# Rates on GpSimd, chunk sums inside the value stage, the key norm as a factor on the scores, 39 slots for the weight stream

## Chip, cores, metric

One Trainium2 chip; the same program runs on 8 cores, each on its own 64 of the 512 positions, with no exchange between cores. The metric is the device time of the slowest core, in microseconds (us).

## What is computed

One layer of a hybrid trunk: stick-breaking attention and a diagonal complex state-space scan (S5) read one normalised input, their gated sum is added to the stream, then comes a convolutional feed-forward part.

```python
xn = rmsnorm(h, norm1_g); proj = xn @ w_in            # q, k, v, u, gates
q = rmsnorm(q, q_norm_g); k = rmsnorm(k, k_norm_g)    # per head of 64
attn = stick_breaking_attention(q, k, v)
# A[t,s] = sigmoid(z_ts) * prod_{s<j<t} (1 - sigmoid(z_tj)), z = q.k / 8
y = s5_ssm(u, ...)                                    # x_t = a x_{t-1} + B u_t; y = Re(C x) + D u
g = gelu(y); ssm = g * sigmoid(g @ w_glu + b_glu)
h = h + (sigmoid(gate_a) * (attn @ w_attn_proj) + sigmoid(gate_s) * (ssm @ w_ssm_proj)) @ w_o
up = causal_dwconv3(rmsnorm(h, norm2_g) @ w_up)
h = h + (silu(up_gate) * up_val) @ w_down
```

Widths: model 1024, attention 4 heads of 64, state-space 512 channels in 32 groups of 16 with 64 states each, feed-forward 2816.

## The kernel before, in words

Each core needs keys, values and state inputs of all positions up to its own, at most 530 columns (`L`), and everything else only for a window of 66 (`W`: its 64 and two more for the convolution). All data is transposed: features on the 128 partitions, positions along the columns. There is no scheduler; each of the engines TensorE (PE), VectorE (DVE), ScalarE (ACT), GpSimd (POOL) and SyncE (SP) runs its list in the written order and waits on named semaphores.

**Front.** For the state input, keys and values, x and the weights are split in a high and a low part and multiplied three times. x and `w_u` come in 8 pieces (k = 0 to 7); for each, ScalarE makes the high parts and the square (`x_high`), VectorE the low parts (`x_low`), GpSimd adds the squares (`square_sum`, semaphore `acc_set`). Between pieces VectorE works out the rates of the 2048 states (`rates`, 128x16 elements each step, `th_set`), ScalarE their sines and magnitudes (`trig_a`), and after the last square GpSimd takes their powers 1 to 7 (`pw`). From the sum of squares comes the per-position norm `rb` (`nv`, ScalarE's Ln and Exp, VectorE's Newton step, semaphore `rb_set`). Angle tables for windows (`sinw`, `cosw`) and chunks (`w_im`, `w_re`) are made by ScalarE (`turns`, `table`) and VectorE (`less_whole`); `w_dec` holds the decay of chunks.

**State input.** `u_s` goes to DRAM and comes back in chunks of 8 positions as `uc` (`u_turn`). GpSimd builds four input maps `g_in` (`input_map`, `g_set`), TensorE turns each in two halves (`turn_map`, 8 in all) into bank 7, ScalarE copies them out (`win_out`, `win_set`), and TensorE multiplies them with `uc` (`chunk_inputs`, 4 in all, `st_ps`). VectorE adds these chunk sums, each times its power, to a start state (`into_window`, `st_read`). The window's own input is `window_inputs` (`bu_ps`); then come `turned_back`, the scan, and a turning on GpSimd.

**Keys and queries.** VectorE multiplies the keys by `rb` and, through mean, Ln, Exp and a Newton step over 128x530, by their own norm (`kss_ps` to `kn_set`); queries likewise (`qn_set`). The scores of five key tiles go to PSUM banks 0 to 4 (`z_ps`), and softplus, suffix sums, exponent and the product with v follow (`z_ln`, `soft_set`, `suf_ps`, `prob_set`, `av_ps`).

**The weight stream.** All other weights are 100 units of 512 KB, `raw`, asked for by SP in the order in which TensorE uses them: q 0 and 1, gates and the attention output up to 19, GLU 20 and 21, state-space output 22 to 25, W_o 26 to 33, and from 34 on the feed-forward units (two up and one down in turn). They land in 37 slots, laid over buffers of the front as these fall free; SP waits for the event that frees the first slot of a group: for the values' last tile before unit 19 (`v_ps`), `z_ps` before 34, `av_ps` before 36, and `st_read` and `bu_ps` of all four parts before 42. Otherwise it waits for `used`, TensorE's count of spent units. From unit 24 on it also waits until the unit four places back has landed, from 71 on three back. TensorE takes a unit of up or gate weights as 16 products of 66 columns (`tile_unit`).

Of the kernel before, what the change touches and what calls it, by code (L numbers as in the profile page):

```python
# [22 lines left out]
ALU = mybir.AluOpType  # L23
# [10 lines left out]
T8 = 8  # L34
# [37 lines left out]
KSS_CUTS = ((0, 0, 400, 1, 0), (0, 400, L, 2, 0), (1, 0, 370, 2, L - 400), (1, 370, L, 3, 0))  # L72

# [13 lines left out]
U_Q, U_ATT, U_GLU, U_SSM, U_WO, U_UP = 0, 11, 20, 22, 26, 34  # L87
U_GATE = (*range(2, 11), *range(13, 20))
# [17 lines left out]
EARLY, U_SLOTS, K_SLOTS, V_SLOTS = 7, 8, 4, 5  # L106
FIRST = EARLY + U_SLOTS + K_SLOTS + V_SLOTS
U_TURN = EARLY + 4
FLIGHT, FLIGHT_UP = 4, 3
AT_SCORES, AT_VALUES, AT_STATES = 34, 36, 42  # L110
OPENED = {AT_SCORES: 2, AT_VALUES: 3, AT_STATES: 8}
SLOTS = FIRST + sum(OPENED.values())


def slot_table():

    slot, before, turn, new, oldest = [], [], [], 0, 0
    fresh = [i < FIRST or any(a <= i < a + n for a, n in OPENED.items()) for i in range(UNITS)]
# [17 lines left out]
GATE_BANKS = (5, 6, 2, 3)  # L136
# [6 lines left out]
def build_program():  # L143
# [16 lines left out]
    with ctx:  # L160
# [27 lines left out]
        ecol = sb("ecol", [P, 2])  # L188
        halfpi = sb("halfpi", [P, 1])
# [11 lines left out]
        g_tmp = sb("g_tmp", [P, RP * T8 * GH])  # L201

        def slots(first, count):
# [3 lines left out]
        EARLY_SLOT, U_SLOT, K_SLOT, V_SLOT, X_SLOT = 0, EARLY, EARLY + U_SLOTS, EARLY + U_SLOTS + K_SLOTS, FIRST - 1  # L207
        KT_SLOT, Q_SLOT, AW_SLOT, VAL_SLOT, IN_SLOT, BT_SLOT, UC_SLOT, TAB_SLOT = (
            FIRST, FIRST + 1, FIRST + 2, FIRST + 4, FIRST + 5, FIRST + 9, FIRST + 11, FIRST + 12)
# [38 lines left out]
        for n, first in (("k", K_SLOT), ("v", V_SLOT)):  # L248
# [7 lines left out]
                 [("bt", [P, KS, 2, P]), ("u_m", [P, RP, KS, W]), ("mod", [P, 2, 2, RP, W]), ("gates", [P, 16, W]),  # L256
                  ("att", [P, 2, W]), ("yg", [P, KS, W]), ("ssm", [P, KS, W]),
                  ("glu", [P, KS, W]), ("craw", [P, 2, PAIRS, GH]), ("cpad", [P, 2, PAIRS, 2 * GH]),
                  ("turn", [P, 2, RP, W]), *slots(X_SLOT, 1)], slots(BT_SLOT, 2))
        at.update(m)  # L260
        raw = [at[f"raw{i}"] for i in range(SLOTS)]
        xraw, x2, bt, mod, u_m, gates, att, yg, ssm, glu, craw, cpad, turn = (m[n] for n in (
            "xraw", "x2", "bt", "mod", "u_m", "gates", "att", "yg", "ssm", "glu", "craw", "cpad",
            "turn"))
# [19 lines left out]
        q_set, qsq_set, ksq_set, kss_ps, kss_v, kr_a, kn_set, qn_set = (sem(n) for n in (  # L284
            "q_set", "qsq_set", "ksq_set", "kss_ps", "kss_v", "kr_a", "kn_set", "qn_set"))
        gate_set = sem("gate_set")
# [3 lines left out]
        z_ps, z_ln, soft_set, later_set, suf_ps, prob_set, av_ps, at_set = (sem(n) for n in (  # L290
            "z_ps", "z_ln", "soft_set", "later_set", "suf_ps", "prob_set", "av_ps", "at_set"))
# [12 lines left out]
        w_dec = red[:].rearrange("p a b r c -> p (a b r c)").rearrange("p (r c) -> p r c", c=NC)  # L304
# [32 lines left out]
        def _(sp):  # L337
# [6 lines left out]
            for i in range(UNITS):  # L344
# [16 lines left out]
                if i == EARLY + U_SLOTS + K_SLOTS:  # L361

                    sp.wait_ge(v_ps, KT)
                    sp.dma_start(bt[:], bt_d).then_inc(bt_in, 16)
                    sp.dma_start(craw[:], c_d).then_inc(c_in, 16)
                if i == AT_SCORES:

                    sp.wait_ge(z_ps, 1)
                if i == AT_VALUES:

                    sp.wait_ge(av_ps, 1)
                if i == AT_STATES:

                    sp.wait_ge(st_read, KS)
                    sp.wait_ge(bu_ps, KS)
# [3 lines left out]
                if i >= FIRST:  # L379

                    ahead = i - (FLIGHT if i < U_UP + SLOTS else FLIGHT_UP)
# [9 lines left out]
        def _(pool):  # L391
            link = linker(pool, pool_link)
            link(pool.memset(negones[:], -1.0))
            link(pool.memset(ecol[:], 1.0 / P))
            link(pool.memset(halfpi[:], np.pi / 2))
# [25 lines left out]
            for k in range(KD):  # L421
                square_sum(k)


# [987 lines left out]
```

## Time and profile before

| | us |
|---|---|
| median of 3 runs | 240.65 (240.44 to 246.21) |
| profiled execution, its own time | 242.1 |
| span of its slowest core (core 0) | 240.5 |
| spans of the 8 cores | 235.2 to 240.5 |
| busy on core 0: PE, PE weight loads, DVE, ACT, POOL | 202.1, 175.2, 142.9, 99.9, 82.9 |
| bytes moved by DMA on core 0 | 63.35 MB, mean 263 GB/s |

The span runs from the core's first to its last instruction; 1.6 us of the execution's own time lie around it. All rows below are of core 0. Busy times overlap each other, so they do not add up.

### The profile page before, as it was taken

How to read it: one execution, taken by the hardware profiler on the slowest of the kernel's cores; microseconds unless marked ns; L12 is line 12 of the kernel's file. 1: busy time of each engine (PE TensorE's matmuls, PEld its weight loads, DVE VectorE, ACT ScalarE, POOL GpSimd, SP SyncE). 2: the span in 40 equal slices, each digit the busy share in tenths (PEclk: the TensorE clock that was granted, in tenths of full speed). 3: DMA queues.
4: the chain of work that ended last, by engine and by line, in shares of the span. 5: the costliest groups of instructions: out<-in, count | busy, mean ns of one | idle time of the engine just before them, and what ended most of it. 6: DMA issues, size and time to landing. Idle time of an engine off the chain costs nothing.

```text
span 240.5 us, 8622 instructions; the slowest of 8 cores (235.2 to 240.5 us)
## 1 busy us (share of the span) xinstructions
PE 202.1 (84%) x3384; PEld 175.2 (73%) x3384; DVE 142.9 (59%) x324; ACT 99.9 (42%) x220; POOL 82.9 (34%) x98
## 2 busy tenths in 40 slices
PE   6868999999989753899899899486999999977583
PEld 6757999999889752788686478476888877765330
DVE  0598986997399981898989320246255544534221
ACT  2793849269849027631313400164234333323110
POOL 1265277889898878426460000000000000000000
PEclk9795999999999997699999999997999999999967
DMA  6999994969996999996928999999988888989841
GB/s 145 251 326 320 302 347 164 245 266 157 280 315 200 279 283 345 314 307 156 279 100 217 326 314 318 322 322 333 311 274 307 260 258 275 286 268 282 279 161 44
DMA packets 19495, 63.35 MB, mean 263 GB/s; under 512 B 2304, under 2 KB 3456, under 8 KB 19200
## 3 DMA queue, kind: packets, MB, share of 16 engines
q1 hardware_dynamic: 18880, 62.02, 83.4%
q10 hardware_dynamic: 576, 0.79, 1.3%
q8 instruction: 27, 0.44, 0.8%
q14 instruction: 12, 0.10, 0.2%
HBM read 61.59 MB, written 1.21 MB: 261 GB/s over the span
## 4 chain that ended last, share of the span: by engine, by line
DMA 47%; PE 27%; DVE 9%; issue 8%; ACT 7%; SPq 1%; DVEq 0%; ACTq 0%
DMA raw<-w_stream 44%; PE ps L1082 6%; PE ps L1020 5%; DMA wur<-w_u 3%; PE ps L1144 2%; PE ps L1066 2%; PE ps L1178 2%; PE ps L1300 2%; DVE u_s L798 2%; PE ps L1053 1%; PE ps L1227 1%; PE ps L1184 1%; PE ps L1213 1%; DVE sinw L757 1%; DVE sm L723 1%
## 5 line engine op out<-in xcount | busy, mean ns | idle before, releaser
L1082 PEld LDWEIGHTS ps<-z,raw 128*64 128x64 f32 x1408 | 48.8, 138 | 20.6 <-issue 19.3
L1082 PE MATMUL ps<-z,raw 128*64 128x66 f32 x1408 | 49.2, 223 | 10.8 <-issue 5.8
L683 ACT ACTIVATE cv<-ut,cols 128x64 f32<-128x64 f32 x44 | 17.0, 433 | 32.5 <-DVE ut L977 32.3
L1300 PE MATMUL ps<-raw,act 128*64 128x512 f32 x88 | 27.5, 664 | 1.0 <-DMA raw<-w_stream 0.9
L1020 PE MATMUL ps<-x,wuh 128*128 128x264 f32 (+1 forms) x128 | 22.3, 318 | 5.0 <-DVE x L710 3.4
L986 DVE SCALAR_TENSOR_TENSOR cv<-ut,cols,cv 128x64 f32<-128x64 f32 x88 | 21.2, 281 | 6.2 <-ACT cv L683 5.1
L1020 PEld LDWEIGHTS ps<-x,wuh 128*128 128x128 f32 x128 | 19.8, 219 | 6.0 <-issue 6.0
L977 DVE TENSOR_TENSOR ut<-ps,nv 128x132 f32<-128x132 f32 x22 | 6.5, 295 | 26.5 <-PE ps L1082 26.3
L1082 PE MATMUL ps<-xw,raw 128*64 128x66 f32 x576 | 19.1, 223 | 2.9 <-issue 2.9
L1082 PEld LDWEIGHTS ps<-xw,raw 128*64 128x64 f32 x576 | 17.8, 137 | 4.5 <-issue 4.4
L1144 PE MATMUL ps<-vh,x 128*128 128x256 f32 x80 | 15.4, 285 | 0.0
L1144 PEld LDWEIGHTS ps<-vh,x 128*128 128x128 f32 x80 | 12.6, 188 | 0.1
L710 DVE SCALAR_TENSOR_TENSOR x<-xraw,cols,x 128x530 fp32r<-128x530 f32 x8 | 10.1, 1264 | 3.6 <-ACT sq L521 2.6
L419 POOL TENSOR_TENSOR acc<-acc,sq 128x530 f32<-128x530 f32 x6 | 8.9, 1484 | 9.1 <-ACT sq L521 8.8
L1020 PE MATMUL ps<-x,wul 128*128 128x264 f32 x64 | 12.0, 316 | 0.1
L401 POOL TENSOR_TENSOR g_tmp<-pw,braw 128x512 f32<-128x512 f32 x8 | 11.5, 1437 | 1.1
L401 POOL TENSOR_TENSOR g_in<-g_in,g_tmp 128x512 f32<-128x512 f32 x8 | 11.4, 1431 | 1.1
L687 ACT ACTIVATE cv<-cv 128x64 f32<-128x64 f32 x22 | 5.6, 256 | 14.9 <-DVE cv L986 14.9
L1144 PE MATMUL ps<-vl,x 128*128 128x256 f32 x40 | 11.2, 281 | 0.0
L1006 PE MATMUL ps<-x,kh 128*128 128x264 f32 x64 | 10.6, 288 | 0.0
L1092 PEld LDWEIGHTS ps<-mixed,raw 128*64 128x64 f32 x256 | 7.8, 137 | 3.8 <-issue 3.8
L1092 PE MATMUL ps<-mixed,raw 128*64 128x66 f32 x256 | 8.3, 223 | 2.7 <-issue 2.6
(226 smaller groups left out, 389.1 us busy)
## 6 DMA issues: line engine op xcount, KB each, us to landing
raw<-w_stream SPq DMA_DIRECT2D x100, 512.0 KB, 6.7
xraw<-x_seq SPq DMA_DIRECT2D x8, 265.0 KB, 8.6
wur<-w_u SPq DMA_DIRECT2D x8, 256.0 KB, 9.1
kr<-w_kv SPq DMA_DIRECT2D x1, 1024.0 KB, 14.4
vr<-w_kv SPq DMA_DIRECT2D x1, 1024.0 KB, 16.8
u_turn<-u_s SPq DMA_DIRECT2D x1, 928.0 KB, 7.7
uc<-u_turn SPq DMA_DIRECT2D x8, 116.0 KB, 4.0
bt<-scan_bt SPq DMA_DIRECT2D x1, 512.0 KB, 5.1
```

The lines of the kernel that those rows point to most:

```text
L401: link(pool.tensor_tensor(o, a, b, op))
L419: pool.tensor_tensor(acc[:], acc[:], sq[k % 2][:], ALU.add).then_inc(acc_set, 1)
L683: act.activation(cv[f % 2][:, part], ut[f % 2][:, part, 0:OWN], ACT.Identity, bias=cols[:, C_CB + t:C_CB + t + 1], scale=cols[:, C_CW + t: ...
L710: dve.scalar_tensor_tensor(x2[:, k, 1, :], xraw[:, k, 1, :], cols[:, C_G1 + k:C_G1 + k + 1], x2[:, k, 0, :].bitcast(F32), ALU.mult, ALU.su ...
L977: dve.tensor_tensor(ut[f % 2][:], up_bank(f)[:, 0:2 * TW].rearrange("p (m q) -> p m q", q=TW)[:, :, 0:W], rate2, ALU.mult).then_inc(ut_set, 1)
L986: dve.scalar_tensor_tensor(cv[f % 2][:, part], ut[f % 2][:, part, tap:tap + OWN], cols[:, t:t + 1], cv[f % 2][:, part], ALU.mult, ALU.add)\
L1006: ins = pe.matmul(o, w_, x_, start=start and i == 0, stop=stop and i == 2)
L1020: ins[m_] = pe.matmul(ps[:, 2 * m_ + half, 0:c1 - c0], w_[:, k, m_ * P:(m_ + 1) * P], x_, start=k == 0 and i == 0, stop=k == KD - 1 and i ...
L1082: ins = pe.matmul(out[part], w_[:, k, part], x[:, k, :], start=k == 0, stop=k == KD - 1)
L1092: ins = pe.matmul(ps[part, banks + bank, i * TW:i * TW + W], w_[:, k, m_ * P + part.start:m_ * P + part.stop], x_, start=first and k == 0 ...
L1144: ins = pe.matmul(o, x2[:, k, a, tok], b[:, k, :], start=k == 0 and n == 0, stop=k == KD - 1 and n == 2)
L1300: ins = pe.matmul(ps[PARTS[half], DOWN_BANK, :], hidden[:, k, :], w_[:, half * D // 2:(half + 1) * D // 2], start=False, stop=k == KF - 1, ...
```

## The change

The order of the stream becomes q, 16 gates (2 to 17), attention output 18 and 19, the rest as before. There are 39 slots. Four things move: the rates and their powers go to GpSimd, from the first transfer on; all `turn_map` and `chunk_inputs` go between the value tiles; the keys are no longer normalised before the scores, but one factor for each key and head (`kmean`, 128x20) multiplies the scores, which TensorE then adds back into PSUM through the identity; and gates are multiplied after or beside the scores, 8 of them in the unused columns of the score banks, with one Sigmoid for all 16.

```diff
-EARLY, U_SLOTS, K_SLOTS, V_SLOTS = 7, 8, 4, 5
+EARLY, U_SLOTS, K_SLOTS, V_SLOTS = 7, 8, 4, 7
-AT_SCORES, AT_VALUES, AT_STATES = 34, 36, 42
-OPENED = {AT_SCORES: 2, AT_VALUES: 3, AT_STATES: 8}
+AT_V, AT_CHUNKS, AT_SCORES, AT_VALUES, AT_STATES = 21, 28, 33, 45, 48
+OPENED = {0: EARLY + U_SLOTS + K_SLOTS, AT_V: V_SLOTS, AT_SCORES: 2, AT_CHUNKS: 5, AT_VALUES: 3, AT_STATES: 3}
...
+                if i == AT_CHUNKS:
+
+                    sp.wait_ge(st_ps, KS)
...
-                if k == 6:
                     act.wait_ge(th_set, 1)
...
+            act.wait_ge(const_in, 16)
+            turns(0)
 
             for i in range(4):
                 n, half = i // 2, slice(i % 2 * KD // 2, (i % 2 + 1) * KD // 2)
...
+            gates_out(0)
+
+            act.wait_ge(z_ps, 2)
             zs = ps[:, 0:KT, 0:HW]
-            link(act.activation(aw[:], zs, ACT.Abs))
+            act.activation(aw[:], zs, ACT.Abs).then_inc(z_ln, 1)
...
+            dve.wait_ge(z_ps, 1)
+            shape = [P, KT, HEADS, W]
+            dve.tensor_tensor(aw[:].rearrange("p k (h q) -> p k h q", h=HEADS),
+                              ps[:, 0:KT, 0:HW].rearrange("p k (h q) -> p k h q", h=HEADS),
+                              kmean[:, 0].rearrange("p (k h) -> p k h", h=HEADS).unsqueeze(3).broadcast_to(shape),
+                              ALU.mult).then_inc(zs_set, 1)
...
+            dve.wait_ge(z_ln, 2)
+            dve.wait_ge(used, U_GATE + 10)
             dve.scalar_tensor_tensor(aw[:], ps[:, 0:KT, 0:HW], 0.0, aw[:], ALU.max, ALU.add).then_inc(soft_set, 1)
```

TensorE's list after the front reads now (one name for each helper):

```python
keys(0); value_rates(); q_tiles(); turn_map(0); turn_map(1); keys(1); q_means()
values(0); k_means(); turn_map(2); turn_map(3); chunk_inputs(0)
values(1); values(2); turn_map(4); turn_map(5); chunk_inputs(1)
values(3); turn_map(6); turn_map(7); chunk_inputs(2)
values(4); chunk_inputs(3); gate_units(0, 0, 2); window_inputs(0)
# scores; then, after zs_set, the scaled scores and the masks through the identity
window_inputs(1); gate_units(0, 2, 2)          # after z_ln 1:
gates_beside(4, 4); window_inputs(2); gates_beside(8, 2)
# after soft_set: sums inside the tiles
gates_beside(10, 2)
# after later_set: sums over later tiles
window_inputs(3)                                # then the product with v, and
gate_units(12)                                  # attention output, y
```

On GpSimd, early in the program, this stood in a row before (`sm` holds the small columns of the states, `acc` the sum of squares, `pw` the powers):

```order
L398 MEMSET q 128x264 [waits pool_link]
L416 TENSOR_TENSOR acc<-sq 128x530 [waits pool_link,sq_set]
L419 TENSOR_TENSOR acc<-acc,sq 128x530 [waits sq_set,acc_set] x6
L401 TENSOR_TENSOR sm<-sm 128x16 [waits trig_a]
L427 TENSOR_SCALAR sm<-sm 128x16 [waits pool_link]
L401 TENSOR_TENSOR pw<-sm 128x16 [waits pool_link] x2
```

and this stands there now:

```order
L403 MEMSET q 128x264 [waits pool_link]
L427 TENSOR_SCALAR sm<-sm 128x16 [waits pool_link,step_a]
L406 TENSOR_TENSOR sm<-sm 128x16 [waits pool_link] x2
L427 TENSOR_SCALAR sm<-sm 128x16 [waits pool_link] x3
L406 TENSOR_TENSOR sm<-sm 128x16 [waits pool_link]
L427 TENSOR_SCALAR sm<-sm 128x16 [waits pool_link]
L406 TENSOR_TENSOR sm<-sm 128x16 [waits pool_link]
L427 TENSOR_SCALAR sm<-sm 128x16 [waits pool_link]
L406 TENSOR_TENSOR sm<-sm 128x16 [waits pool_link]
L438 TENSOR_SCALAR sm<-sm 128x16 [waits pool_link]
L421 TENSOR_TENSOR acc<-sq 128x530 [waits sq_set]
L424 TENSOR_TENSOR acc<-acc,sq 128x530 [waits sq_set,acc_set] x3
```

Rate steps stand ahead of the first sum of squares, and only three further sums ahead of the wait for ScalarE's sines.

On TensorE, at the end of the last value tile, this followed before (`vh` and `x` are the values' product, `uc,g_in` a chunk sum, `xw,raw` a gate unit, `q,kT` the scores):

```order
L1144 MATMUL ps<-vh,x 128x256
L1066 MATMUL ps<-uc,g_in 64x58 [waits win_set,u_in]
L1066 MATMUL ps<-uc,g_in 64x58 x15
L1082 MATMUL ps<-xw,raw 64x66 [waits v_set,raw_in2]
L1082 MATMUL ps<-xw,raw 64x66 x15
```

and now (`u_m,bt` are the window's inputs):

```order
L1176 MATMUL ps<-vh,x 128x256
L1086 MATMUL ps<-uc,g_in 64x58 [waits win_set,st_read]
L1086 MATMUL ps<-uc,g_in 64x58 x15
L1102 MATMUL ps<-xw,raw 64x66 [waits raw_in2]
L1102 MATMUL ps<-xw,raw 64x66 x15
L1102 MATMUL ps<-xw,raw 64x66 [waits raw_in3]
L1102 MATMUL ps<-xw,raw 64x66 x15
L1189 MATMUL ps<-u_m,bt 128x264 [waits um_set,bt_in,v_set]
L1189 MATMUL ps<-u_m,bt 128x264
L1196 MATMUL ps<-q,kT 128x132 [waits k_set,qn_set,st_read]
```

The chunk sum after the values was the first of four and is now the last, and two gate units, not eight, stand ahead of the scores.

On SP, the slots that open with the values' end and after; before:

```order
L383 DMA raw<-w_stream 128x1024 x3
L364 DMA bt<-scan_bt 128x1024 [waits v_ps]
L365 DMA craw<-scan_c 128x512
L383 DMA raw<-w_stream 128x1024 x5
```

and now:

```order
L387 DMA raw<-w_stream 128x1024 [waits used] x2
L365 DMA bt<-scan_bt 128x1024 [waits v_ps]
L366 DMA craw<-scan_c 128x512
L387 DMA raw<-w_stream 128x1024 x3
L387 DMA raw<-w_stream 128x1024 [waits raw_in1]
```

Two units more, on the slots of the spent q units, stand ahead of the wait for the values.

## Rows read from the trace of the kernel before

**Rows 1.** SP's waits: line, whom it waited for, us in total, times, longest

```profile
SPq L363 <- PE ps L1144: 11.9, 1, 11.9
...
SPq L374 <- DVE red L846: 6.8, 1, 6.8
SPq L371 <- PE ps L1227: 5.1, 1, 5.1
```

**Rows 2.** windows: stretch, length, busy us of engines, PE clock, DMA share, GB/s

```profile
79.30:135.00 55.70, 44.49 (x730) 36.67 (x726) 44.47 (x88) 18.45 (x28) 29.15 (x36) 0.94 0.84 257
...
170.00:233.80 63.80, 55.90 (x1283) 44.32 (x1279) 28.38 (x115) 19.54 (x57) 0.00 (x0) 0.97 0.87 274
```

**Rows 3.** chain that ended last: start us, us, what

```profile
71.47 2.85 PE ps L1144 x24
...
134.75 6.88 DMA raw<-w_stream
...
225.02 7.53 DMA raw<-w_stream
```

**Rows 4.** timeline, SP: start us, us, line, operation, tile, count

```profile
75.25 2.97 SPq L383 DMA_DIRECT2D raw<-w_stream  x5
...
84.89 14.77 SPq L383 DMA_DIRECT2D raw<-w_stream  x10
```

**Rows 5.** page, DMA issues: tile, queue, count, KB each, us to landing

```profile
bt<-scan_bt SPq DMA_DIRECT2D x1, 512.0 KB, 5.1
...
const<-constants ACTq DMA_DIRECT2D x1, 386.0 KB, 14.0
```

**Rows 6.** timeline, ACT: the last is one pass over the scores

```profile
28.28 1.99 ACT L541 ACTIVATE kh<-kr 128x1024 fp32r<-128x1024 f32 x2
...
35.54 1.28 ACT L545 ACT_TABLE_LOAD   x1 [3.37 <-DVE nv L776]
...
48.91 3.86 ACT L560 ACTIVATE w_im<-const,sm 128x58 f32<-128x58 f32 x16 [5.61 <-DVE sm L745]
...
90.95 1.27 ACT L634 ACTIVATE aw<-ps 128x1320 f32<-128x1320 f32 x1 [3.81 <-PE ps L1189]
```

**Rows 7.** timeline, DVE: a low part of x, and the last step of rb

```profile
10.53 1.95 DVE L710 SCALAR_TENSOR_TENSOR x<-xraw,cols,x 128x530 fp32r<-128x530 f32 x1 [1.90 <-ACT sq L521]
...
39.97 0.71 DVE L705 SCALAR_TENSOR_TENSOR rb<-sq,rb 128x530 f32<-128x530 f32 x1
```

**Rows 8.** timeline, POOL: two small steps, first of map 1, last of map 3

```profile
33.39 1.01 POOL L401 TENSOR_TENSOR g_tmp<-pw 128x16 f32<-128x16 f32 x1
...
34.54 0.22 POOL L401 TENSOR_TENSOR pw<-pw,g_tmp 128x16 f32<-128x16 f32 x1
...
56.09 1.52 POOL L401 TENSOR_TENSOR g_in<-pw,braw 128x512 f32<-128x512 f32 x1
...
81.85 1.27 POOL L401 TENSOR_TENSOR g_in<-g_in,g_tmp 128x512 f32<-128x512 f32 x1
```

**Rows 9.** timeline, PE: rates, means, q units, map, chunk sum, suffix sums, warming

```profile
46.24 1.17 PE L1116 MATMUL ps<-ecol,rb 128*128 128x2 f32 x10
...
59.77 2.03 PE L1130 MATMUL ps<-sq,const 128*128 128x400 f32 x8 [0.20 <-ACT sq L585]
...
61.72 2.09 PE L1082 MATMUL ps<-xw,raw 128*64 128x66 f32 x64
...
67.74 0.46 PE L1135 MATMUL ps<-qs,const 128*128 128x132 f32 x2 [0.89 <-ACT qs L605]
...
70.87 0.60 PE L1053 MATMUL ps<-const,g_in 128*128 128x128 f32 x4
...
74.26 1.15 PE L1066 MATMUL ps<-uc,g_in 128*64 128x58 f32 x32
...
100.45 2.39 PE L1213 MATMUL ps<-aw,const 128*128 128x264 f32 x10
...
128.49 4.56 PE L1196 MATMUL ps<-const 128*128 128x512 f32 x10
```


## What will the change do to the time?

> **What bounds the kernel now.** I read the chain that ended last first, from its end. From about 125 us on it holds hardly anything but transfers of the weight stream: each link runs from the request of a unit to its landing, and the landing releases the next request [rows 3]. The last starts at 225.02 and lasts 7.53; then come the last products and the output. TensorE is not what is late there: from 170 to 233.8 it is busy for 55.9 of 63.8 us [rows 2], so it could have begun the feed-forward part some 8 us later and ended as now. The stream, then, sets the end, and the question is where it loses time before 125 us. Between 79.3 and 135 the DMA share is 0.84 [rows 2]: about 9 of 55.7 us lie idle. SP's waits name them: 5.1 us for the product with v and 6.8 for the chunk sums' reads, both for slots [rows 1] (part of each is covered by units under way). Ahead of that SP waited 11.9 us for the value tiles. Where SP is free, the pace is this: five units are asked for from 75.25 on, the sixth at 84.89, when the second of them has landed, and the fifteenth at 99.34 (the end of the second row less its own 0.33) [rows 4]. Nine units in 14.45 us, 1.61 each.
>
> **The change to the stream.** Up to the values' last tile two more units are asked for (19 and 20, on the spent q slots). Slots for 21 to 34 then open with `v_ps`, `st_ps` and `z_ps`, those for 35 to 44 with spent gate units, and only 45 waits for `av_ps`, 48 for the states. If the values end at T, unit 21 is asked for at T + 0.9, as unit 19 is now. With T 5.5 us later than now (below), it comes 5.5 us later and two units further on. At 1.61 each, the request for 48, which is the landing of 44, falls at 84.89 + 5.5 + 22 x 1.61 = 125.8. Now unit 44 lands at 134.7, where the link that starts at 134.75 begins [rows 3]. That is 8.9 us earlier, provided no wait of the new list comes due late. The stream after unit 44 is unchanged: same count in flight, same pace, so 8.9 us stay to the end.
>
> **When do the values end?** Now they end at 71.47 + 2.85 = 74.3 [rows 3]. For the changed list I go through the front.
>
> *ScalarE sets rb.* `turns(0)`, 3.86 us [rows 6], now stands before the four copies of key and value weights, and needs the constants, 14.0 us under way [rows 5]; they come at about 28, when these copies start now (28.28). So copies from 32.2 to 36.2 (a pair takes 1.99), then table load 1.28, Ln and Exp 0.65 each with gaps: 39.0. VectorE's Newton step takes 2.4, so rb is set at 41.5, against 40.7 now (39.97 + 0.71 [rows 7]). Taking the rates off VectorE makes pieces 4 to 7 of x earlier by some 4 us, and this is hidden: TensorE ends its part of the front 3 us earlier and waits for ScalarE's copies of u, to 39.9, against 40.3 now (the rates' 46.24 less eight key steps of 0.74) [rows 9]. Bounds: if the constants came 2 us earlier nothing is gained on TensorE's side beyond 2; if ScalarE is held in the front by late squares, it is 2 to 3 later.
>
> *TensorE's value stage.* Keys, rates, q units and the five value tiles (2.85 each [rows 3]) are there before and after. What differs: six maps more at 0.44 to 0.60, which I take at 0.44, since the rest is the run-out of the last product: 2.6; three chunk sums at 1.1: 3.3; `k_means`, now 2.0 for four wide products, becomes 15 small ones [rows 9]. The row nearest is that of the rates, five products with 128 columns of weights in 1.03 to 1.17 us [rows 9], so 3.1 to 3.5; below, if loads overlapped fully, 1. I take 3.1, since weights change for each: 1.1 more. Two waits, of 0.20 and 0.89 before the means [rows 9], go, and the start is 0.4 earlier: T = 74.3 + 2.6 + 3.3 + 1.1 - 1.1 - 0.4 = 79.8, 5.5 us later than now; with the bounds of the terms, 77 to 83. ScalarE and VectorE stay ahead of it by my walk (the closest: the second keys' squares are ready 1 to 2 us before `k_means` wants them).
>
> *GpSimd.* Its maps took 56.09 to 83.1 for the last three, 9.0 each [rows 8]. `xw` can start when rb is set, if the powers and map 0 are done. The powers now mostly lie between squares, so map 0 runs at about 34 to 43, xw to 45.5, map 3 is done at 72.5, and TensorE wants it at about 75 (T less a value tile, two maps and a chunk sum). Two us of cover.
>
> **The attention stage, on TensorE.** From T: a chunk sum 1.1, two gate units 1.9, then `window_inputs` must wait for `bt`, which is asked for at T and takes 5.1 [rows 5]: 84.9. With 1.1 for it and 2.5 for the scores: 88.5. The factor is one VectorE pass over 1320 columns; ScalarE's takes 1.27 [rows 6], I take 1.6 with a gap, bounds 1.3 and 3. Identity and masks: the five products of suffix sums of the same form take 2.2 [rows 9], masks 0.9, so 93.2. Here stands a new wait: `gates_out(0)` is ahead of Abs on ScalarE and needs two gate units that TensorE runs only after the masks and a window input, 3.0 us; Abs starts at 96.6, ends at 97.9, and Exp and Ln follow to 100.9. TensorE meanwhile runs six gate units and a window input to 104.6, and softplus waits for these: 106.2. Suffix sums 2.2, two gates 1.9, sums over later tiles 1.8: 112.1 (now 104.6: 100.45 + 2.39 [rows 9], and 1.8). Exp 1.3, product with v 2.5: 116.3. Then four gate units, attention output, products for y: the warming products start at 124, against 128.49 now [rows 9]. So the attention chain itself is 7 us later, but the eight gate units and the two chunk sums that came after or before it are inside, and the rest of TensorE's list comes 4.5 to 5 us earlier. With 8 us of room in the tail even 0 would nearly do: the stream decides by about 3 us.
>
> Two waits of the stream to check: unit 45 would be asked for at 121.0 and needs `av_ps` at 116.3, 4.7 us of cover; unit 48 at 125.8 needs the last window input's products, at 113. Both hidden.
>
> **Sum.** Span 240.5 - 8.9 = 231.6; with the 1.6 around it that is 233.2, against the profiled execution's 242.1. That execution is 1.45 above the median of 240.65, so the median comes to 231.7 (233.2 - 1.45).
>
> **Rule against row.** Beside POOL's first sum a low part of x took 1.95 us, from 10.53 to 12.48 [rows 7]; and a 128x16 step on GpSimd takes 0.22 alone and 1.01 in another place [rows 8]. The Trainium skill (SBUF — State Buffer, Who interferes with whom) says that VectorE with two SBUF inputs and GpSimd reading SBUF hold a common port in turn, for a whole instruction. The trace agrees. It speaks against moving the rates to GpSimd, next to VectorE's low parts.
>
> **Rivals.** *GpSimd or ScalarE is late in the front* (0.23). Twelve rate steps at 0.37 with their gap make 4.4 us; at 1.01 they make 12. ScalarE, which now wants the angles after piece 3, then waits, and the squares and maps start some 5 us later. With two us of cover, T moves by 3, or more if the constants are late too: 234 to 239. For it: the slow steps of rows 8. Against: VectorE gives the angles to ScalarE only between pieces 6 and 7 now, and GpSimd is idle until the first squares. *The slots open but the transfers run no faster* (0.08). All cores now ask without a break; if the 22 units go at the 274 GB/s of the tail [rows 2], 0.30 us more each, 6.6 us are lost: 238.3. Against: no break between 135 and 170 either, and there the chain's links of four units take 6.9 [rows 3], 1.7 each. *It doesn't do what it says: chunk sums not inside the values.* If map 3 comes as now at 83.1, TensorE waits, T = 88, 8.2 later than forecast, and the stream gains 0.7: 240. This is the far end of the first rival and has 0.03 of its chance. *Slower than before* (0.05): TensorE's clock. The stage has four waits of about 2 us, at 82.8, 88.5, 96.2 and 104.6; its clock over this stretch is 0.94 now [rows 2]. If the full 2.4 GHz gave way to 1.2 after these, up to 24 us of work between 84 and 116 would take twice as long. `av_ps` may slip 4.7 us for nothing, then each us costs one; the gain is gone at a slip of 14, that is if more than half of this work runs at the lower clock. All of it: 231.7 + 24 - 4.7 = 251. *More than forecast* (0.12): values end 2 us earlier by shorter maps and means, and the tail is a little faster, 227 to 229.
>
> **How the numbers follow.** The forecast, 229 to 234, has 0.52. Its neighbours give the range: 227 takes in most of the better case, 238.5 most of the first rival. A time within 2% (4.8 us) can't be told from no change; faster ends at 235.8: 0.52 + 0.12 and about half of the first rival, 0.75. Within 2%: 0.20. Slower: 0.05.
>
> **What would show it.** In the changed profile: values' end near 79, rb at 41 to 42, map 3 before 75, Abs near 97, suffix sums done near 112, no SP wait of over 2 us for a slot between 80 and 135, unit 44 landed near 126, the chain's tail again all transfers. I am wrong if a wait on `st_ps`, `used` or `av_ps` stands among SP's waits after 80, or if the tail's chain turns to TensorE.

## The result: slower by 7.5%, and the profile after

| | before | after |
|---|---|---|
| median of 4 runs | 241.15 us (240.44 to 246.21) | 259.91 us (257.02 to 264.33) |
| ratio to before | | 1.075, 95% interval 1.063 to 1.087 |
| span of core 0, profiled execution | 240.5 | 258.2 |
| spans of the 8 cores | 235.2 to 240.5 | 251.1 to 258.2 |

Forecast were 231.7 us, in a range of 227.0 to 238.5. Slower had a chance of 0.05 there, by another mechanism than the one that the runs show. Disturbed executions, in which the cores of a die show a lower clock and take longer, are left out of all ratios here but not out of the medians and spreads; where only one other is left (e1 250.28, e6 262.59, e11 255.40) no ratio is given.

**Who is late at the end.** The page's chain of the changed kernel, shares of the span by engine and by line:

```profile
PE 63%; DVE 11%; issue 10%; POOL 7%; DMA 3%; ACT 3%; ACTq 0%; POOLq 0%; DVEq 0%; SPq 0%
PE ps L1102 25%; PE ps L1113 7%; PE ps L1342 7%; PE ps L1176 6%; PE ps L1215 3%; DVE u_s L821 2%; PE ps L1021 2%; POOL acc L424 2%; DMA bt<-scan_bt 2%; PE ps L1068 2%; PE ps L1252 2%; PE ps L1086 2%; DMA cols<-columns 1%; POOL pw L406 1%; PE ps L1189 1%
```

In [rows 3] the end was a chain of transfers; now it is TensorE's own products, unit after unit. This was one of the two signs by which the prediction said that it would be wrong; the other, a wait of SP on `av_ps` (the product with v), is there too, with 2.2 us.

**SP's waits**, the answer to [rows 1] (line, for whom, us, times, longest):

```profile
SPq L386 <- DMA raw<-w_stream: 96.5, 74, 3.5
SPq L364 <- PE ps L1176: 22.9, 1, 22.9
...
SPq L351 <- DVE u_w L824: 14.2, 1, 14.2
...
SPq L375 <- PE ps L1281: 2.2, 1, 2.2
```

Between the values' end and the tail the stream does what was forecast: of the two waits of 6.8 and 5.1 us for slots, only 2.2 are left (L375, for the product with v), and the landings set its pace. But it starts late: SP stands 22.9 us at the value tiles, and 14.2 for u.

**VectorE on the way to rb and u**, timeline, the answer to [rows 7]:

```profile
35.80 3.31 DVE L788 TENSOR_TENSOR kl<-kr,kh 128x1024 fp32r<-128x1024 f32 x2
39.03 2.13 DVE L788 TENSOR_TENSOR vl<-vr,vh 128x1024 fp32r<-128x1024 f32 x1
41.09 2.21 DVE L801 TENSOR_TENSOR v<-const,sm 128x928 f32<-128x928 f32 x1
43.22 1.61 DVE L734 SCALAR_TENSOR_TENSOR sq<-nv,rb 128x530 f32<-128x530 f32 x1
...
46.47 1.59 DVE L736 SCALAR_TENSOR_TENSOR rb<-sq,rb 128x530 f32<-128x530 f32 x1
...
51.03 2.79 DVE L821 TENSOR_TENSOR u_s<-u_tile,rb 128x264 f32<-128x264 f32 x2
...
54.83 1.04 DVE L821 TENSOR_TENSOR u_s<-ps,rb 128x264 f32<-128x264 f32 x2
```

The last Newton step took 0.71 us before, now 1.59. rb is set at 48.1 instead of 40.7. The last part of u is read at 56.9; in the kernel before it was read at 45.2:

```profile
44.99 0.22 DVE L801 TENSOR_TENSOR u_w<-ps,rb 128x66 f32<-128x66 f32 x1
```

GpSimd at the same time, the answer to [rows 8] (map 0 runs from here to 47.5):

```profile
36.18 1.85 POOL L406 TENSOR_TENSOR g_in<-pw,braw 128x512 f32<-128x512 f32 x1 [0.20 <-POOL pw L406]
...
42.46 1.80 POOL L406 TENSOR_TENSOR g_in<-pw,braw 128x512 f32<-128x512 f32 x1
```

**TensorE**, the answer to [rows 9]: rates, q units, key means, chunk sum, the attention stage and the warming products:

```profile
57.05 2.27 PE L1136 MATMUL ps<-ecol,rb 128*128 128x2 f32 x10 [10.21 <-DVE u_w L824]
59.25 3.72 PE L1102 MATMUL ps<-xw,raw 128*64 128x66 f32 x64
...
95.48 1.15 PE L1086 MATMUL ps<-uc,g_in 128*64 128x58 f32 x32
...
100.31 1.13 PE L1189 MATMUL ps<-u_m,bt 128*128 128x264 f32 x4 [1.80 <-DMA bt<-scan_bt]
...
106.03 0.68 PE L1252 MATMUL ps<-aw,const 128*128 128x264 f32 x2 [2.34 <-DVE aw L916]
...
116.18 5.56 PE L1102 MATMUL ps<-xw,raw 128*64 128x66 f32 x128 [2.19 <-ACT aw L668]
...
126.65 2.46 PE L1268 MATMUL ps<-aw,const 128*128 128x264 f32 x10 [1.80 <-DVE aw L927]
...
149.03 5.77 PE L1215 MATMUL ps<-const 128*128 128x512 f32 x10
```

The rates come after a wait of 10.2 us, and take 2.27 instead of 1.17; the q units 3.72 instead of 2.09. The values end at 95.6 (79.8 forecast), the warming products start at 149.0 (124 forecast). The clock goes with the longer products: it is 0.52 from 57 to 63 us, where rates and q units run, against 1.00 under the same products before, and 1.00 again from 63 to 70. Windows of the changed kernel: stretch, length, busy us, PE clock, DMA share, GB/s:

```profile
40.00:57.00 17.00, 6.84 (x56) 6.62 (x54) 16.52 (x17) 5.85 (x21) 14.94 (x12) 0.77 0.32 123
57.00:95.60 38.60, 38.55 (x406) 37.47 (x408) 24.53 (x36) 17.16 (x30) 19.77 (x14) 0.88 0.66 186
95.60:149.00 53.40, 42.52 (x756) 38.06 (x756) 30.75 (x64) 12.89 (x18) 25.15 (x34) 0.90 0.95 301
...
170.00:233.80 63.80, 51.36 (x1193) 43.71 (x1194) 25.51 (x98) 19.76 (x53) 0.00 (x0) 0.95 0.87 276
```

### The profile page after: what moved, and what is told of

Same layout as the page of the kernel before. It is cut to its first block, busy times and chain, and to the rows that moved or that the text cites. A ratio compares the mean times of both kernels' runs of the same rounds, so it can differ in the third digit from the quotient of the medians.

```text
span 258.2 us, 8649 instructions; the slowest of 8 cores (251.1 to 258.2 us)
## 1 busy us (share of the span) xinstructions
PE 209.6 (81%) x3416; PEld 183.3 (71%) x3416; DVE 135.2 (52%) x303; ACT 94.4 (37%) x207; POOL 87.2 (34%) x112
## 4 chain that ended last, share of the span: by engine, by line
PE 63%; DVE 11%; issue 10%; POOL 7%; DMA 3%; ACT 3%; ACTq 0%; POOLq 0%; DVEq 0%; SPq 0%
PE ps L1102 25%; PE ps L1113 7%; PE ps L1342 7%; PE ps L1176 6%; PE ps L1215 3%; DVE u_s L821 2%; PE ps L1021 2%; POOL acc L424 2%; DMA bt<-scan_bt 2%; PE ps L1068 2%; PE ps L1252 2%; PE ps L1086 2%; DMA cols<-columns 1%; POOL pw L406 1%; PE ps L1189 1%
## 5 line engine op out<-in xcount | busy, mean ns | idle before, releaser
L1342 PE MATMUL ps<-raw,act 128*64 128x512 f32 x88 | 24.2, 595 | 1.0 <-DVE act L985 1.0
L1035 PE MATMUL ps<-x,wuh 128*128 128x264 f32 (+1 forms) x128 | 20.7, 300 | 4.2 <-DVE x L741 2.8
L1102 PE MATMUL ps<-xw,raw 128*64 128x66 f32 x576 | 21.6, 243 | 2.2 <-ACT aw L668 2.2
L1102 PEld LDWEIGHTS ps<-xw,raw 128*64 128x64 f32 x576 | 20.7, 157 | 3.5 <-issue 3.3
L1035 PEld LDWEIGHTS ps<-x,wuh 128*128 128x128 f32 x128 | 18.0, 200 | 5.2 <-issue 5.2
L406 POOL TENSOR_TENSOR g_in<-g_in,g_tmp 128x512 f32<-128x512 f32 x8 | 13.5, 1687 | 1.1
L1113 PE MATMUL ps<-mixed,raw 128*64 128x66 f32 x256 | 9.5, 240 | 3.2 <-issue 3.2
L1113 PEld LDWEIGHTS ps<-mixed,raw 128*64 128x64 f32 x256 | 9.0, 155 | 4.4 <-issue 4.3
L406 POOL TENSOR_TENSOR g_in<-pw,braw 128x512 f32<-128x512 f32 x8 | 11.1, 1386 | 1.2 <-POOL g_in L406 0.4
L718 ACT ACTIVATE cv<-cv 128x64 f32<-128x64 f32 x22 | 5.6, 256 | 15.8 <-DVE cv L1001 15.8
L741 DVE SCALAR_TENSOR_TENSOR x<-xraw,cols,x 128x530 fp32r<-128x530 f32 x8 | 8.2, 1023 | 5.7 <-ACT sq L548 5.7
## 6 DMA issues: line engine op xcount, KB each, us to landing
wur<-w_u SPq DMA_DIRECT2D x8, 256.0 KB, 8.1
```

The costliest lines, as they stand in the source:

```text
L406: link(pool.tensor_tensor(o, a, b, op))
L741: dve.scalar_tensor_tensor(x2[:, k, 1, :], xraw[:, k, 1, :], cols[:, C_G1 + k:C_G1 + k + 1], x2[:, k, 0, :].bitcast(F32), ALU.mult, ALU.su ...
L1035: ins[m_] = pe.matmul(ps[:, 2 * m_ + half, 0:c1 - c0], w_[:, k, m_ * P:(m_ + 1) * P], x_, start=k == 0 and i == 0, stop=k == KD - 1 and i ...
L1102: ins = pe.matmul(out[part], w_[:, k, part], x[:, k, :], start=start and k == 0, stop=k == KD - 1, skip_group_check=not start)
L1113: ins = pe.matmul(ps[part, banks + bank, i * TW:i * TW + W], w_[:, k, m_ * P + part.start:m_ * P + part.stop], x_, start=first and k == 0 ...
L1342: ins = pe.matmul(ps[PARTS[half], DOWN_BANK, :], hidden[:, k, :], w_[:, half * D // 2:(half + 1) * D // 2], start=False, stop=k == KF - 1, ...
```

## Theories

**A**: GpSimd's early powers bring map 0 beside VectorE's way to rb and u, and each slows the other. **B**: TensorE's new order leaves the wait for u without cover. **C**: the attention stage has waits of its own. **D**: the stream has room, TensorE sets the end. **E** (formed later): the warming products have lost their wait.

In this table times are medians over the 8 cores of a profiled execution, read from the timelines: rb set; last part of u read; last value tile done; y ready for Gelu; span. The last column is the span less y. In the executions of e4 to e6 and e9 to e13 two to six cores have a mean clock under 0.89, so a difference of a microsecond or two between their rows shows little.

| kernel | rb | u | values | y | span | rest |
|---|---|---|---|---|---|---|
| before | 40.8 | 45.4 | 73.7 | 134.3 | 237.9 | 103.6 |
| after | 48.4 | 57.2 | 95.7 | 150.3 | 253.0 | 102.7 |
| e1_xw_first | 43.5 | 52.4 | 91.2 | 144.7 | 248.1 | 103.4 |
| e2_keys_first | 48.5 | 57.4 | 97.0 | 152.2 | 255.9 | 103.7 |
| e3_xw_and_keys | 43.2 | 52.2 | 90.1 | 144.6 | 246.7 | 102.1 |
| e4_abs_first | 48.7 | 57.5 | 96.2 | 146.0 | 250.3 | 104.3 |
| e5_front_and_abs | 43.3 | 52.3 | 87.9 | 139.7 | 244.0 | 104.3 |
| e6_pool_quiet | 43.5 | 47.8 | 97.8 | 152.3 | 256.0 | 103.7 |
| e7_stream_late | 48.8 | 57.6 | 96.4 | 151.0 | 254.2 | 103.2 |
| e8_decay_late | 42.2 | 51.2 | 88.4 | 138.1 | 241.1 | 103.0 |
| e9_values_first | 41.9 | 50.9 | 82.5 | 135.1 | 237.8 | 102.7 |
| e10_factor_first | 41.9 | 50.9 | 82.8 | 135.2 | 239.7 | 104.5 |
| e11_no_warm | 48.4 | 57.2 | 96.3 | 150.5 | 254.2 | 103.7 |
| e12_no_warm_best | 42.2 | 51.2 | 82.5 | 133.2 | 238.9 | 105.7 |
| e13_gates_cover | 42.6 | 51.6 | 82.7 | 132.8 | 236.0 | 103.2 |

## Experiments

**e6_pool_quiet: A by itself.**

```diff
+            pool.wait_ge(u_set, KS)
             input_map(0)
```

> The changed kernel, with GpSimd holding back map 0, xw and all maps until VectorE has read the last part of u: a look at VectorE's durations with nobody at the common port. Theory A: low parts of keys 1.7 us, Newton steps 0.7, the u_s rows 1.1 and u_w rows 0.3 as before the change; from ScalarE's rb to the last part of u 7 to 8 us with the decay pass, instead of 18.3. The time itself stays above 255, since map 0 comes at about 56 and the last map at about 87. Rival (durations depend on ScalarE's traffic or on the transfers): the rows stay above 1.4 times those before.

Measured: 263.0 us (2 runs). VectorE's timeline on core 0, then GpSimd's first map (idle for 11.8 us before it):

```profile
37.13 2.35 DVE L789 TENSOR_TENSOR kl<-kr,kh 128x1024 fp32r<-128x1024 f32 x2
...
40.53 1.12 DVE L802 TENSOR_TENSOR v<-const,sm 128x928 f32<-128x928 f32 x1
41.57 0.70 DVE L735 SCALAR_TENSOR_TENSOR sq<-nv,rb 128x530 f32<-128x530 f32 x1
...
45.12 1.06 DVE L822 TENSOR_TENSOR u_s<-u_tile,rb 128x264 f32<-128x264 f32 x2
...
46.13 1.05 DVE L822 TENSOR_TENSOR u_s<-ps,rb 128x264 f32<-128x264 f32 x2
```
```profile
48.39 1.11 POOL L406 TENSOR_TENSOR g_in<-pw,braw 128x512 f32<-128x512 f32 x1 [11.78 <-DVE u_w L825]
```

Every slow row is back at its old size, with the same ScalarE and the same transfers around it: A is shown. (The `kl` row is two passes: 3.31 us in the changed kernel, 2.35 here. The expectations of e1 and e6 take the 3.31 for one pass.) From ScalarE's rb (40.0) to the last of u (48.2) it takes 8.2 us, against 18.3. The u_s pass from an SBUF copy (`u_tile`) took 2.79 us beside GpSimd and 1.06 without; the pass that reads u from PSUM took 1.04 and 1.05. The Trainium skill (SBUF — State Buffer, Who interferes with whom) says that VectorE contends with GpSimd's reads when two of its inputs lie in SBUF, and, outside its two-port modes, does not with at most one. The trace agrees on both halves. TensorE here waits 11.6 us for xw, so the median values' end is no earlier (97.8).

**e1_xw_first, e2_keys_first, e3_xw_and_keys: A and B on the clock.** On GpSimd and on TensorE, alone and together:

```diff
-            input_map(0)
             pool.wait_ge(rb_set, 1)
...
-            for r in range(1, KS):
+            for r in range(KS):
```
```diff
             keys(0)
+            keys(1)
             value_rates()
             q_tiles()
             turn_map(0)
             turn_map(1)
-            keys(1)
```

> The changed kernel with one move on GpSimd: xw is made first, right after rb, and all four input maps follow it. GpSimd is then idle while VectorE makes the low parts of the keys, the decay pass, the Newton steps and most of rb's use. Theory A (GpSimd's early map 0 slows VectorE through the common port): low parts of keys back to 1.7 us each from 3.31, Newton steps to 0.7 from 1.5, rb set at 42 to 43 instead of 48.0, all of u set by 49 instead of 56.9; map 0 ends near 55, so TensorE waits for it after the q units, values end some 3 to 6 us earlier than 95.6, time 254 to 257. Theory B (only TensorE's order matters, VectorE's durations have another cause): VectorE's durations stay, map 0 and the last map come 9 us later, time 262 or more.

> The changed kernel with one move on TensorE: the second key tile comes before the value rates and the q units, as cover for the wait for u and xw. Theory B (order): the wait of 10.2 us for the last part of u falls to 4 to 5 us, values end 5 to 6 us earlier (about 90), warming products likewise, time 253 to 255. Theory A alone (the rest of the front is late anyway, maps and ScalarE limit the values): values end less than 3 us earlier and the time stays within 2 us of 259.9. VectorE's durations and rb at 48 should not move under either.

> Both moves together: xw before map 0 on GpSimd, second keys before the rates on TensorE. If A and B are both real: rb at 42 to 43, no wait of over 2 us for u on TensorE, values end at 82 to 88, bounded by the last map (ready near 83 to 85) rather than by u; time 247 to 252. If only one is real the time equals the better of the two single moves within 1.5 us.

Measured: e1 256.11 us (250.28 to 260.66), e2 264.34 (1.081, 1.061 to 1.101), e3 254.87 (1.042, 1.030 to 1.054). With xw first, rb comes 4.9 us earlier and the values end 4.5 earlier, as theory A expected. B alone gains nothing and falls as a cause by itself. Both together missed their windows: the values end at 90.1 (82 to 88 expected), 1.1 before e1, and y is where e1 has it. TensorE's timeline of e2 on core 0:

```profile
57.41 2.27 PE L1136 MATMUL ps<-ecol,rb 128*128 128x2 f32 x10 [4.39 <-DVE u_w L824]
...
70.93 0.56 PE L1155 MATMUL ps<-epscol,nv 128*128 128x4 f32 x2 [3.12 <-ACT sq L614]
```

The wait for u is 5.8 us shorter, but many products behind it still run slower (rates 2.27, a chunk sum 1.97 instead of 1.15), and the key means now wait 3.1 us for ScalarE, which takes the second keys late.

**e4_abs_first: C.**

```diff
-            gates_out(0)
-
             act.wait_ge(z_ps, 2)
...
+            gates_out(0)
             act.wait_ge(suf_ps, 1)
...
-            dve.wait_ge(used, U_GATE + 10)
+            dve.wait_ge(used, U_GATE + 8)
...
-            gates_beside(8, 2)
...
-            gates_beside(10, 2)
+            gates_beside(8, 4)
```

> The changed kernel with the front untouched and the attention stage reordered: on ScalarE the copy of the first four gates comes after Abs, Exp and Ln instead of before them; gate units 8 and 9 go behind the sums inside the tiles, so that softplus waits for 8 gate units instead of 10. Theory C (these two waits cost on the path): Abs starts 3 to 4 us earlier than 114.7 at the same end of the values, warming products 4 to 6 us earlier than 149.0, time 254 to 256. Rival (the work is only moved, TensorE has the same products to do before y and no idle time is removed): within 1.5 us of 259.9.

Measured: 258.53 us, 1.065 (1.054 to 1.077); the median Abs starts 14.9 us after the values' end instead of 18.7, and y comes 49.8 after it instead of 54.6. C is real, worth 4 to 5 us up to y; the time, that of the slowest core, gives 1.4 of them, which is less than expected (254 to 256); the two slowest cores of the profiled execution have a clock of 0.85.

**e7_stream_late: D.**

```diff
                 if i == AT_SCORES:
 
                     sp.wait_ge(z_ps, 1)
+                    sp.wait_ge(soft_set, 1)
```

> The changed kernel with the stream held back: SP asks for unit 33 only after softplus is done (about 126.5 us) in place of about 118, so that unit 44 lands some 8 us later, near 151. If the end is set by TensorE and the stream has 11 to 17 us to spare there, the time moves by less than 3 us. If the stream still sets the end, it moves by 7 to 8, to 267.

Measured: 261.58 us (257.48 to 266.23), 1.068 (1.053 to 1.083), which can't be told from the changed kernel. But the room is spent. On core 5 unit 44 lands at 151.4 instead of 142.4, the span grows from 252.7 to 255.0, and the chain of the end is again transfers:

```profile
239.25 5.38 DMA raw<-w_stream
244.71 4.83 DMA raw<-w_stream
```

So D holds. From this one core (9.0 us later landing, 2.3 us longer span) I estimate that the stream had about 6 to 7 us to spare, not the 11 to 17 that the expectation names.

**e5_front_and_abs, e8_decay_late, e9_values_first: how much comes back.** e5 joins e3 and e4, and on ScalarE `k_out(1)` follows `k_out(0)` instead of `table(0)`. e8 takes the decay pass off the way to rb (its Exp on ScalarE comes later too, and the last low part of the value weights, `kv_low(3)`, sooner). e9 puts the last value tile ahead of the last maps:

```diff
-            dve.wait_ge(const_in, 16)
...
-            dve.tensor_tensor(w_dec, const[:, K_CI:K_CI + NC].unsqueeze(1).broadcast_to(shape),
-                              s(S_LST8).unsqueeze(2).broadcast_to(shape), ALU.mult).then_inc(tab_rate, 1)
             dve.wait_ge(nv_set, 1)
...
             dve.tensor_copy(rv[:], ps[:, 7, 0:2 * KT]).then_inc(rv_set, 1)
+            dve.tensor_tensor(w_dec, const[:, K_CI:K_CI + NC].unsqueeze(1).broadcast_to(shape),
+                              s(S_LST8).unsqueeze(2).broadcast_to(shape), ALU.mult).then_inc(tab_rate, 1)
             less_whole(0)
```
```diff
             values(3)
+            values(4)
             turn_map(6)
             turn_map(7)
             chunk_inputs(2)
-            values(4)
             chunk_inputs(3)
```

> The changed kernel with both front moves (xw before the maps, second keys before the rates), the copy and squares of the second keys right behind those of the first on ScalarE, and the attention reorder (gates copied after Abs, Exp and Ln; softplus waits for 8 gate units). Theory (the loss is late values plus a longer attention stage, and TensorE then carries it to the end one to one): the wait of 1.8 to 3.1 us before the key means goes, values end at 85 to 88, warming products start at 129 to 132, and the end comes about 108 after that, 237 to 242 in all: no longer slower than the kernel before. Rival (what is won in front is lost again to a lower TensorE clock or to the stream, which has only 3 units of its lead): above 247.

> As the run with front and attention moves, and on top the decay pass (128x928 on VectorE) taken off the way to rb: it and its Exp on ScalarE come after u is read, and the last low part of the value weights comes before the value rates are copied. Theory A's second part (the pass adds 1.1 to 2.2 us to rb): rb set at about 42, u read 1 to 1.5 us earlier, values end 1 to 2 us earlier if the chain of VectorE sets them, not at all if TensorE's own work or the maps do; time 0 to 2 us below that run.

> As the run with the decay pass moved, and on top the last value tile ahead of the last two map halves and of the third chunk sum (on ScalarE its copy likewise): TensorE then doesn't wait for GpSimd's last map, which is ready near 81 to 82 since all maps now follow xw. Values end at 83 to 85 instead of 87 to 90, the stream starts 4 us earlier, and the transfer of bt lies under the maps and chunk sums. If those waits (2 to 4 us for maps, 1.5 for bt) were on the path, warming products start 3 to 5 us earlier, near 129, and the time is 242 to 244. If the stream now sets the end, it gains the 4 us as well; if only the clock of the tail decides, it stays at 246.

Measured: e5 250.58 us, 1.026 (1.015 to 1.037): missed, 8 us above its window, where the expectation's rival stood (a lower TensorE clock takes back what the front gives). The values end as expected; the warming products start at 134.2 in the median, 129 to 132 expected, and y comes at 139.7, just where e3 and e4 together put it (140.3); cores 0 and 1, at clocks of 0.86 and 0.87, end last. e8 246.39, 1.012 (1.002 to 1.022): rb and u 1.1 us earlier, the values no earlier (88.4), the time 4 us better than e5, more than the two at most that was expected, with a higher clock on core 0 (0.956 against 0.859): how much of the 4 us is the clock was not separated. e9 247.86 (241.67 to 249.55), 1.009 (1.002 to 1.016): the values end at 82.5 (83 to 85 expected) and y 3 us earlier; TensorE's wait for GpSimd's last map (2.9 us in e8 on core 0) is gone.

**e10_factor_first, e12_no_warm_best, e13_gates_cover, e11_no_warm: what is left in the attention stage.** e10 moves the factor pass ahead of `turned_back(0)` and gates 2 and 3 ahead of the wait for it; e11 and e12 leave out `keep_warm(5)`, products whose results nobody reads, from the changed kernel and from e10; e13 puts gates 8 and 9 back before softplus.

```diff
+            gate_units(0, 2, 2)
             pe.wait_ge(zs_set, 1)
...
             window_inputs(1)
-            gate_units(0, 2, 2)
```
```diff
                     pe.wait_ge(bu_read, KS)
-                    keep_warm(5)
                     pe.wait_ge(scan_dve, 1)
```

> As the run before it in this call, with the factor pass ahead of turned_back(0) on VectorE and gate units 2 and 3 between the scores and the identity products on TensorE, as cover for that pass. The wait of 2.4 to 2.9 us for the factor goes, the window input and scans are later but not late: Abs 1 to 2 us earlier, warming products 2 us earlier, time 240 to 243, which is level with the kernel before. If VectorE's scans become what y waits for, nothing is gained over the run before it.

> The changed kernel, with only the five warming products ahead of the last part of y left out. In the trace of the changed kernel VectorE has ended the last scan at 142.0, while these products start at 144.6 to 149.0 and take 4.6 to 5.8 us; before the change the same products ran while the scan was still going on. Theory E (they have lost their wait and now stand on TensorE's path): y 4.6 to 5.8 us earlier, time 254 to 256 against 259.9. Rival (without them the following products run at the lower clock, and it all comes back): within 1.5 us.

> The same leaving out on top of the last version (all front moves, last value tile first, attention reorder, factor first). There the last scan ends at 124.7 on core 4 and the warming products run from 129.5 to 134. With theory E the time falls by 4 to 4.6 us to 239 to 241, level with or up to 1% below the kernel before; the stream has 4 to 10 us of slack near the end in that version, so it may take back up to 2 us.

> As the run before it, with gate units 8 and 9 back ahead of the sums inside the tiles (softplus waits for 10 gate units again). TensorE idled 2.7 us there for softplus; the two units take 2.0 and hold softplus up by about 1.0. If idle time on TensorE is what the attention stage loses, 1 us earlier; if the chain through softplus is, 1 us later. Both are within what the timing can tell, so the trace (start of y) decides.

Measured: e10 245.42 us, 1.013 (1.005 to 1.021); e11 259.63 (255.4 to 263.4); e12 244.02, 1.007 (1.003 to 1.011); e13 244.18, 1.007 (1.001 to 1.013). e10's Abs is 3.5 us earlier, y not: nothing gained. e11 leaves E open in the changed kernel. On core 4 the last scan is done at 142.0 and the products started at 144.6, yet leaving them out brought this:

```profile
143.91 1.17 PE L1307 MATMUL ps<-scan,cpad 128*32 128x66 f32 x58
147.69 0.66 PE L1307 MATMUL ps<-scan,cpad 128*32 128x66 f32 x6 [2.61 <-issue]
148.28 2.08 PE L1215 MATMUL ps<-const 128*128 128x512 f32 x2
150.28 3.70 PE L1113 MATMUL ps<-yg,raw 128*64 128x66 f32 x64
```

TensorE idles for 2.6 us without a wait that the profile shows, its clock from 145 to 150 us is 0.69 where it was 1.00, and the GLU units take 3.70 instead of 2.09: y is 1.3 us earlier on this core and the GLU units end 1.3 later. The median y, 150.5, tells little, as cores 2, 3, 6 and 7 of this execution have clocks of 0.84 to 0.85. On the other four (0.92 to 0.95, like the changed kernel's) y is 6.2, 4.3, 1.4 and 0.5 us earlier and the span 1.8 to 6.2 us shorter. So leaving the products out probably gains, less than the 4.6 to 5.8 expected; one execution of each doesn't settle it. On the best version the same cut brought y 2 us earlier (e12); the time, 239 to 241 expected, stayed at 244.0, with six cores at clocks of 0.85 to 0.88. e13's y, 132.8 against 133.2, doesn't decide its question.

e13's spans by core show what is left:

```profile
core 0: 230.6 us, clock 0.960
core 1: 235.4 us, clock 0.951
core 2: 239.5 us, clock 0.865
core 3: 241.1 us, clock 0.861
core 4: 233.2 us, clock 0.960
core 5: 233.6 us, clock 0.956
core 6: 242.1 us, clock 0.862
core 7: 236.6 us, clock 0.870
```

Four cores end at 230.6 to 235.4, where those of the kernel before end at 235.2 to 240.5; the other four, at a clock of 0.86 to 0.87, set the time. The same shows over all executions on record: cores with a mean clock of 0.94 or more end at 234.5 us on average in e13 (37 spans) and at 236.9 in the kernel before (335 spans). At a like clock e13's order is thus some 2 us ahead, and the lower clock of the other cores takes it back. No version beat the kernel before.

## Why the prediction was wrong, by its own steps

- **The stream's pace and slots: right but for one slot.** SP waits 2.2 us for the product with v before unit 45, where 4.7 us of cover were forecast, and for no other slot longer; unit 44 lands 47.5 us after the values' end (143.15 and 95.6 on core 0), where 46.0 were forecast (125.8 and 79.8).
- **"it could have begun the feed-forward part some 8 us later and ended as now" (TensorE): wrong.** The 7.9 us without products in [rows 2] were read as room. Most of it is idle time that TensorE has even if nothing is late: in the changed kernel no wait for a transfer is left in the tail, and 12.4 of the same 63.8 us are idle; after 155 us its waits under "issue" sum to 12.2. In the kernel before, the waits for transfers after 135 us sum to 5.0 us. TensorE's waits, before (from 135 us), then after (from 155 us):

```profile
PE ps L1082 <- DMA raw<-w_stream: 4.1, 3, 2.4
PE ps L1300 <- DMA raw<-w_stream: 0.9, 2, 0.6
```
```profile
PE ps L1102 <- issue: 9.0, 7, 2.8
PE ps L1113 <- issue: 3.2, 1, 3.2
```

The last column of the table says what the 5.0 us were worth: from y to the end it is 102 to 106 us in all 15 kernels, bound by the stream or not. The changed kernel has y 16.0 us later than the kernel before, by the medians, and gets 0.9 of them back. A late y goes to the end nearly one to one; the room was about 1 us, not 8.
- **rb at 41.5, u right behind it: wrong, the largest step.** ScalarE was as walked (rb's Exp ends at 38.6, forecast 39.0). VectorE's durations were taken from a trace in which GpSimd did something else at that time: its last square was followed by powers, small steps until 43.5 (the last of them: `43.21 0.28 POOL L401 TENSOR_TENSOR pw<-pw,g_tmp 128x48`). The walk moved map 0 to "about 34 to 43" and left VectorE's rows as they were. The common port was weighed for the twelve small steps and not for the map that these steps made early. Cost against the kernel before: 7.4 us at rb, 11.7 at the last of u, of which e6 gives back 9.4 (57.2 to 47.8). The decay pass, new in that place and missing from the walk, has 1.1 us of it with GpSimd idle (1.12 in e6; rb 1.1 earlier in e8).
- **Values' end 79.8: missed by 15.8 us.** The 10.2 us wait comes from the step above and from the order on TensorE; the lower clock behind it costs 2.7 more on the rates (1.1) and q units (1.6) alone. With the port, the order and the maps mended (e9) the values end at 82.5, but two halves of a map and a chunk sum, about 2 us, then stand behind them. With these counted it would be about 84.6, an estimate from e9's rows: this sum was some 5 us short, not 16.
- **The attention stage, 44.2 us from the values' end to the warming products: 53.4 on core 0, 48.9 in the median of the cores.** The four waits stand where they were named, 1.8 to 2.3 us each. Mis-sized were the identity and mask products (5.0 us against 3.1) and the gates behind Abs (5.56 against 3.7), both at a lower clock (0.66 from 106 to 111, 0.69 from 116.2 to 121.7). Missed on core 0 was an idle stretch of 2.1 in the middle of the attention output, with slower products behind it (clock 0.61 from 143.4 to 149). e4 shows 4 to 5 us of order in it, which the forecast had priced at nothing because "the stream decides"; in e8, with that order and the early front, the stage takes 44.7 in the median.
- **The rivals.** The first (ScalarE or GpSimd late in the front) has the right place and the wrong mechanism: GpSimd was not late at first but early. The slower case named the clock, which did fall to 0.90 over the stage and to 0.52 ahead of it (57 to 63 us), but as a part of the loss.

What was not separated: how much of the 0.88 and 0.90 clocks follows from the idle 10.2 us. The 0.52 stands right behind it; but the clock falls once more, to 0.57 from 76 to 80, behind the small products of the key means and without a wait (the first chunk sum takes 1.97 us there instead of 1.15). e3 has no such wait and ends its values only 1 us before e1, on cores whose clocks range from 0.889 to 0.958.

## What to carry to other kernels

Work that is moved earlier on GpSimd changes the durations of everything on VectorE beside which it lands, if both inputs lie in SBUF: re-price those rows, and let GpSimd wait where VectorE's result is awaited by all. Idle time of an engine is room only where its waits name the transfer or engine that is late; take the sum of these waits as the most that it can be (5.0 us here, of which 0.9 came true), not the span less the busy time. When a stream gets free, the next bound is the work ahead of it: walk that first.

## What the runs showed of the hardware

- The clock of pairs of cores. In e13 the two cores 0 and 3 of one die do the same work; windows of core 0, then of core 3:

```profile
175.00:200.00 25.00, 24.93 (x612) 19.98 (x608) 13.09 (x54) 9.06 (x28) 0.00 (x0) 1.00 0.91 288
200.00:228.00 28.00, 23.29 (x487) 17.38 (x486) 12.56 (x49) 8.74 (x25) 0.00 (x0) 1.00 0.74 232
```
```profile
175.00:200.00 25.00, 23.56 (x482) 19.06 (x480) 10.42 (x43) 7.20 (x21) 0.00 (x0) 0.81 0.85 262
200.00:228.00 28.00, 27.64 (x576) 22.91 (x574) 12.90 (x53) 9.01 (x26) 0.00 (x0) 0.81 0.82 263
```

From 95 us to the end the clock of core 3 is 0.77 to 0.83 in every stretch, and its end is 10.5 us later. Neighbours (2 and 3, 6 and 7) share it. The Trainium skill (TensorE: Matmul & The Clock Gate, Seeing it yourself) names a peak-current limit that takes a whole die to 13/16 of the clock once a third core of the die runs dense matmuls, and holds it while the load lasts. The trace agrees on the size (0.81) and on how long it holds, not on the die: cores 0 and 1 stay at 0.96 and 0.95 beside cores 2 and 3. Two or more pairs have a mean clock under 0.89 in 10 of the 12 executions of e12 and 11 of the 13 of e13; in the kernel before it is one pair or more in 10 of 55. If denser work on TensorE brings it on, a version that closes TensorE's gaps pays for it in this way; that was not settled by a run.
- Who loses at the common port differs. Beside the low parts and the decay pass a map step of 128x512 took 1.8 to 2.1 us and VectorE's passes 1.4 to 2 times their time without it; beside the u_s passes the map steps kept 1.1 to 1.3, and VectorE lost alone (2.79 for two, 1.06 without).
- TensorE idle under "issue", up to 3.2 us at a time, stands between products of 66 columns where the profile shows no wait. In e11, without the wide warming products, 2.6 us of it appear on core 4 in a place where the changed kernel has none.
